# A decoder step in which VectorE makes all eight lower parts ahead of the output projection and the gate

## The diff under test

GpSimd's `rest_of`, its two calls and its semaphore `h_lo` go. VectorE's `rest_of` runs over all eight tiles, in the order in which ScalarE makes the high ones. The counts in `low_part`, which tell TensorE what to wait for, follow.

```diff
-LOW_SPLIT = 4
...
-        h_hi, h_lo = sem("h_hi"), sem("h_lo")
+        h_hi = sem("h_hi")
...
         def low_part(n0, k):
 
-            by_pool, by_vector = {R_A: (None, 0), R_B: (0, 8), R_MLP[0]: (None, 12), R_GLU: (4, 20), R_MLP[1]: (None, 24)}[n0]
-            if by_pool is None:
-                return h_lo_v, by_vector + k + 1
-            return (h_lo, by_pool + k + 1) if k < LOW_SPLIT else (h_lo_v, by_vector + k - LOW_SPLIT + 1)
+            return h_lo_v, {R_A: 0, R_B: 8, R_MLP[0]: 16, R_GLU: 24, R_MLP[1]: 32}[n0] + k + 1
...
-            def rest_of(n0, dst):
-
-                for k in range(LOW_SPLIT):
-                    pool.wait_ge(h_hi, n0 + k + 1)
-                    pool.tensor_tensor(dst[:, k, LO, :], hT[:, k, :], dst[:, k, HI, :].bitcast(F32), ALU.subtract)\
-                        .then_inc(h_lo, 1)
-
...
-            rest_of(R_B, zR)
...
-            rest_of(R_GLU, zR[:, KT:, :, :])
...
             def rest_of(n0, dst):
 
-                for k in range(LOW_SPLIT, KT):
+                for k in range(KT):
                     dve.wait_ge(h_hi, n0 + k + 1)
                     tt(dst[:, k, LO, :], hT[:, k, :], dst[:, k, HI, :].bitcast(F32), ALU.subtract).then_inc(h_lo_v, 1)
```

## The computation

```python
    o = jnp.concatenate(outs, axis=1).reshape(B, L, N_HEADS * D_V)
    return o @ w_o, c_kv, k_pe
...
    y = (y + d.astype(jnp.float32) * h.astype(jnp.float32)).astype(h.dtype)
    g = jax.nn.gelu(y)
    ab = g @ w_glu
    out = ab[..., :D] * jax.nn.sigmoid(ab[..., D:])
...
        xp = xp + op
        xs = xs + osm
        xp = xp + _mlp(_rmsnorm(xp, norm_mlp[i]), mlp_w1[i], mlp_w2[i])
        xs = xs + _mlp(_rmsnorm(xs, norm_mlp[i]), mlp_w1[i], mlp_w2[i])
```

## The kernel as it stood

| what | value |
| --- | --- |
| time, median of 3 runs | 1593.34 us (1590.21 to 1595.96) |
| time of the profiled execution | 1595.32 us |
| its span in the trace | 1593.5 us |
| mean granted TensorE clock | 0.977 of full speed |
| TensorE busy | 1499.0 us, 94% |
| VectorE busy | 771.5 us, 48% |
| ScalarE busy | 604.8 us, 38% |
| GpSimd busy | 369.6 us, 23% |

### One profiled run, no edit

One profiled execution on the slowest core, in us unless ns is written; L12 is line 12 of the kernel. 1 busy time (PEld: TensorE's weight loads), 2 busy tenths in 40 slices (PEclk: granted clock), 3 DMA queues, 4 the chain that ended last, 5 costly groups with the idle time before them and its releaser, 6 DMA issues.

```text
span 1593.5 us, 32114 instructions
## 1 busy us (share of the span) xinstructions
PE 1499.0 (94%) x11463; PEld 1417.0 (89%) x11463; DVE 771.5 (48%) x1226; ACT 604.8 (38%) x1085; POOL 369.6 (23%) x430
## 2 busy tenths in 40 slices
PE   5978998889999899999999998789999999999997
PEld 5966676688887899999999998779999999999997
DVE  3866656555553543442343454964444433343332
ACT  6344545475553333321133333342243311233233
POOL 0286776344310102200022142020012200022000
PEclk9999999999999999999999999899999999999998
DMA  7123233333433122322232465512222232222321
GB/s 177 24 60 86 85 91 102 111 97 92 116 91 116 54 80 81 91 80 81 77 85 87 166 160 161 194 31 83 79 80 79 79 93 79 80 79 80 92 67 60
DMA packets 245282, 147.62 MB, mean 93 GB/s; under 512 B 42071, under 2 KB 239614, under 8 KB 244190
## 3 DMA queue, kind: packets, MB, share of 16 engines
q1 hardware_dynamic: 237826, 138.35, 30.1%
q0 software_dynamic: 6704, 7.20, 1.8%
q10 hardware_dynamic: 684, 1.18, 0.2%
HBM read 128.42 MB, written 18.26 MB: 92 GB/s over the span
## 4 chain that ended last, share of the span: by engine, by line
PE 84%; DVE 9%; ACT 3%; issue 3%; DMA 1%; ACTq 0%; SPq 0%; DVEq 0%
PE bank L869 61%; PE bank L789 7%; PE bank L1127 3%; PE bank L1092 3%; PE bank L932 2%; PE bank L992 2%; PE bank L949 1%; DVE arena L2063 1%; PE bank L980 1%; DVE arena_parts L1858 1%; DVE tmpa L2061 1%; DVE tmpa L2060 1%; DVE tmpa L2352 1%; DVE arena L2379 1%; ACT arena L1388 1%
## 5 line engine op out<-in xcount | busy, mean ns | idle before, releaser
L869 PE MATMUL bank<-arena_parts,wR 128*128 128x288 f32 x4224 | 566.2, 295 | 6.7 <-ACT arena_parts L1465 3.7
L869 PEld LDWEIGHTS bank<-arena_parts,wR 128*128 128x128 f32 x4224 | 561.9, 188 | 8.9 <-issue 6.7
L869 PE MATMUL bank<-side_parts,wR 128*128 128x288 f32 x3360 | 447.2, 295 | 1.1 <-DVE tmpa L2424 1.1
L869 PEld LDWEIGHTS bank<-side_parts,wR 128*128 128x128 f32 x3360 | 445.4, 188 | 1.5 <-issue 1.3
L1872 DVE TENSOR_TENSOR wR<-wraw,wR 128x1024 fp32r<-128x1024 f32 x159 | 232.8, 1464 | 238.6 <-ACT wR L1451 237.2
L753 POOL TENSOR_TENSOR arena_parts<-sq,arena_parts 128x576 f32 x64 | 91.7, 1433 | 674.1 <-ACT arena_parts L1682 674.1
L1451 ACT ACTIVATE wR<-wraw 128x1024 fp32r<-128x1024 f32 x159 | 167.2, 1051 | 201.8 <-PE bank L869 187.4
L1388 ACT ACTIVATE arena<-bank 128x256 f32<-128x256 f32 (+9 forms) x223 | 95.7, 445 | 138.5 <-PE bank L789 89.2
L1679 ACT ACTIVATE tmpa<-bank 128x576 f32<-128x576 f32 x64 | 41.8, 653 | 195.1 <-PE bank L869 195.1
L2275 DVE TENSOR_TENSOR sq<-tmpa 128x576 f32<-128x576 f32 x64 | 48.5, 758 | 126.9 <-ACT tmpa L1679 126.9
L2203 DVE TENSOR_TENSOR kpR<-bank,rstd 128x576 f32<-128x576 f32 x32 | 24.2, 758 | 127.9 <-PE bank L869 127.9
(11 more groups left out here) (301 smaller groups left out, 1616.5 us busy)
## 6 DMA issues: line engine op xcount, KB each, us to landing
wraw<-in_mlp_w SPq DMA_DIRECT2D x128, 512.0 KB, 4.1
side<-in_cache_ckv SPq DMA_DIRECT2D x128, 128.0 KB, 2.1
wraw<-in_ssm_w_glu SPq DMA_DIRECT2D x16, 512.0 KB, 4.0
s_state_to_out<-side SPq DMA_DIRECT2D x16, 256.0 KB, 2.5
s_in_to_state<-yblk SPq DMA_DIRECT2D x8, 512.0 KB, 2.6
s_in_to_out<-side SPq DMA_DIRECT2D x64, 64.0 KB
wraw<-in_mla_w_o SPq DMA_DIRECT2D x8, 512.0 KB, 5.2
side<-s_in_to_state SPq DMA_DIRECT2D x2, 2048.0 KB, 13.0
```

The costliest lines, as they stand in the source:

```text
L869: return pe.matmul(bank[:, a, 0:HALF], wR[:, s, wp, k, :], tokens(k, xp)[:, a * HALF:(a + 1) * HALF], start=(first and j == 0), stop=(last ...
```

## Timing with the edit

About level: a run takes 0.3% less time than it did.

| what | before | after |
| --- | --- | --- |
| time, median of 22 runs each | 1595.15 us (1589.53 to 1597.92) | 1590.32 us (1583.21 to 1596.43) |
| ratio | | 0.997, 95% interval 0.996 to 0.9979 |
| time of the profiled execution | 1595.32 us | 1592.3 us |
| its span in the trace | 1593.5 us | 1590.6 us |
| mean granted TensorE clock | 0.977 | 0.975 |

The change makes the kernel 4.8 us faster (0.3%; the interval is 3.3 to 6.4 us). The page of after, its engines' busy time (share, instructions) and its chain by engine: GpSimd's busy 369.6 us have become 356.2 us, and VectorE's 771.5 us have become 772.5 us with eight instructions more.

The account below looks back on a forecast made before the run. TensorE was taken to bound nearly the whole span, with VectorE ending last at the two places. 1.7 us at the projection and 1.6 us at the gate sum to 3.3 us: 1593.3 less 3.3 is 1590.0 us, range 1586 to 1594.

Parts of the forecast that it names:

- That VectorE, and not TensorE, ended the two places: Output projection and gate: VectorE ends last; the second block's low weights are ready at 534.53 and 1070.02.
- That GpSimd is what slows VectorE: Both places: beside GpSimd VectorE's subtraction has a median of 1536 ns; alone it should need about 0.76 us a tile.
- The way to the other side: Both places: ScalarE's work slows VectorE, eight tiles take 11.2 us, time 1600 us; slower by over 0.3% had chance 0.05.
- The projection's term: Output projection: VectorE's eight tiles take 6.1 us, low weights ready at 532.8 in place of 534.53, 1.7 us won.
- Its TensorE term: Output projection: TensorE's 48 matmuls without a wait take 7.0 us and end near 532.5, just before the weights.
- The gate's term: Gate: low weights ready near 1068.3 in place of 1070.02, TensorE's 48 matmuls ending near 1068.3 too, 1.6 us won.
- the case it set aside: Gate: TensorE is slow there, and less than 1.6 us is won; no size given.
- The sum: Both places together: 3.3 us won, 1593.3 less 3.3 is 1590.0 us, 0.2%.
- within: Whole kernel: the time changes by no more than 0.3% either way, chance 0.77.

## Looking back

### Why the prediction was right, and where its sizes were off

The main cause of the gain: GpSimd and VectorE subtracting at the same time hold each other up, and VectorE's last tile, with the low weights of the second block behind it, ended the first block at both places. VectorE alone makes eight tiles in 5.44 us; of the split, with GpSimd starting at the first high tile, the last tile came 7.9 us after that start (525.50 to 533.39). With GpSimd's old subtractions left running beside VectorE's eight, the eight took 10.40 us and the kernel 1602.05 us against 1595.36 us before. The traces of the two kernels show 2.75 us of the 4.8 us at the two places, 2.45 us at the output projection and 0.30 us at the gate; the rest is in the medians alone, and no trace shows where it lies.

- That VectorE, and not TensorE, ended the two places held: with VectorE sooner, TensorE runs through the second block without a wait.
- That GpSimd is what slows VectorE held. In the split a subtraction on VectorE took 743 to 1989 ns, median 1536, the shortest after GpSimd had ended; alone it has 754 ns, all of them between 751 and 758. With GpSimd's old subtractions beside it the same instruction took 1954 to 2025 ns at the projection. It isn't that both engines read the same tile: in the split they work on different ones, and VectorE's longest took 1989 ns there too. The Trainium skill's page "SBUF — State Buffer", section "Who interferes with whom", says that a VectorE instruction with two inputs in SBUF contends with a GpSimd instruction that reads SBUF. These traces agree, at 0.75 us alone and about 2 us beside it.
- The way to the other side, ScalarE's work slowing VectorE, with 1600 us, is refuted by the same 751 to 758 ns: ScalarE writes its high tiles, 668 ns each, during most of them.
- The projection's term was mis-sized: 1.7 us predicted, 2.45 us measured between ScalarE's first high tile and the third residual (VectorE's addition of the third finished block to the layer's input), in the trace of the change, and 2.43 us (20.51 against 22.94 us) in that of a kernel with the change at the projection alone (1593.02 us, ratio 0.9984). The prediction gave eight tiles 0.76 us each, 6.1 us; they follow each other at 0.68 us, 5.44 us in all, since one starts before the one ahead has ended. Its TensorE term, 7.0 us for the first block's 48 matmuls, was good enough: the first residual waits for TensorE until 6.9 us after the first matmul (524.79 to 531.67).
- The gate's term, 1.6 us and less if TensorE is slow there, is the step that failed as a number, and the case it set aside is the one that the trace shows. It let TensorE end the first block about 7.2 us after its first matmul, and no row that it names gives that; ScalarE, waiting for TensorE, reads that block 9.1 us after that matmul (1057.77 to 1066.87), since the block starts at 1.2 GHz. TensorE idles 2.1 us ahead of the gate; with ten extra matmuls in that idle time it was 6.9 us (1056.32 to 1063.19). In four of the five traces without this filler the granted clock falls to 1.2 GHz there and stays so into the block. Before, VectorE hid this: the gate's first residual (VectorE's product of its two halves) came 16.64 to 16.67 us after the first high tile with a short stretch at the lower level and with a long one, and 16.65 us with none. Now TensorE ends last, so the stretch is paid: 16.37 us with a long one (0.3 us won), 14.22 us with none (2.43 us won). With the change at the gate alone the runs gained 1.6 us, interval 0.2 to 3.0, though its trace gained 0.15 us there. The Trainium skill's page "TensorE: Matmul & The Clock Gate", section "What's actually happening", says that TensorE's clock has two levels, set by how busy the engine has been. The traces agree on the levels, at 0.50 behind the idle time in four traces and 1.00 in both where it was filled, but in one trace the same idle time was followed by 1.00.
- The sum was 3.3 us and the measured gain 4.8 us, interval 3.3 to 6.4. That the time of 1590.3 us lies on the predicted 1590.0 us is luck in part: before, at 1593.34 us from 3 runs, is 1595.15 us from 22, and this shift made up for a gain 1.5 us above the forecast. In the traces, too, the projection won more than its term and the gate less. At a ratio of 0.997 the result sits on the border of 0.3% that the chances were given for; "within" had 0.77.

Left open: how often the changed kernel has a short stretch at the lower clock at the gate, or none, and with it whether the 2 us that the medians gained beyond the traces were won there. The two traces in which TensorE ended last at the gate after a start at the lower clock (the changed kernel, and the change at the gate alone) both had long ones, and the runs without a trace don't show it.

### What to carry to other kernels

Before halving a VectorE job with GpSimd, look at whether the two would run at the same moment: here four and four took 7.9 us, and VectorE alone made all eight in 5.44 us. A trace shows it when the shortest and the median duration of one instruction form are far apart (743 and 1536 ns): look at what ran beside each. When another engine's wait goes away, TensorE can become the last to end, and its granted clock, hidden until then, starts to count. Filling a short idle time ahead of such a block with matmuls is then worth a try: in one pair of traces it took 2.15 us off this stage (16.37 to 14.22 us), while the medians of the runs didn't show it.

### What the hardware showed that was not expected

Two engines in each other's way took turns almost instruction by instruction: beside GpSimd, VectorE's subtractions (0.75 us alone) took 1.95 to 2.03 us, and GpSimd's (1.43 us at their shortest) up to 1.95 us. VectorE's four began 1.9 us apart (523.9 to 529.7), so a pair took 1.9 us: less than the 2.18 us of one after the other, but far more than the longer of the two. And 2.1 us without a matmul ahead of the gate, after matmuls that had run at 2.4 GHz, were followed by the lower clock at the start of the block in four of the five traces without the filler; it rose again only 3.0 to 5.8 us into a block in which TensorE was mostly busy. In the fifth, with GpSimd busy beside VectorE, the block began at 2.4 GHz and the clock fell only at 1072.7, after TensorE's later waits for VectorE's tiles; what sets that trace apart stays open.
